# A two-layer recurrent decoder: four dense and two mixer weight slots, and sample states cast one unit earlier

**Trace summary.** How to read it: one execution, slowest core, us unless ns; L and a number is a source line. 1 busy time by engine, 2 the same in 40 slices (tenths; PEclk the granted TensorE clock), 3 DMA queues, 4 the chain that set the end, 5 groups by cost and what they waited for, 6 DMA issues and landing times.

```text
span 2894.5 us, 46899 instructions; the slowest of 8 cores (2870.0 to 2894.5 us)
## 1 busy us (share of the span) xinstructions
PE 2165.5 (75%) x13392; PEld 1281.2 (44%) x13392; DVE 1628.3 (56%) x4478; ACT 1247.1 (43%) x3068; POOL 203.6 (7%) x381
## 2 busy tenths in 40 slices
PE   2538746897776798798797797887669876667877
PEld 1224423454444355355454454444335544444556
DVE  5646656476445555455567567465536455666543
ACT  3344444544433435435454454333534442445432
POOL 0000000000000000000000000000000100000000
PEclk8768877998888799899998898988769987778989
DMA  5666799664799644454444453555456547344445
GB/s 124 146 164 172 149 202 241 175 191 133 193 219 217 201 169 168 148 173 153 134 155 137 151 159 126 196 162 193 150 169 199 172 135 220 117 131 131 157 161 198
DMA packets 109559, 484.35 MB, mean 167 GB/s; under 512 B 13944, under 2 KB 48128, under 8 KB 61824
## 3 DMA queue, kind: packets, MB, share of 16 engines
q0 software_dynamic: 55824, 357.87, 44.4%
q1 hardware_dynamic: 53488, 123.48, 13.1%
HBM read 470.97 MB, written 82.44 MB: 191 GB/s over the span
## 4 chain that ended last, share of the span: by engine, by line
PE 56%; DVE 18%; DMA 10%; ACT 9%; issue 7%; DVEq 1%; SPq 1%; ACTq 0%; POOL 0%; POOLq 0%
PE pd L630 36%; PE pb L630 11%; DMA wd<-wD 3%; PE pd L641 2%; DMA keepD<-wd 2%; DVE hn L1559 2%; DMA h<-xT 1%; PE pb L821 1%; DVE Usf L1403 1%; DVE h L1920 1%; ACT junk L1252 1%; DMA wm<-keepM 1%; PE pt L845 1%; DVE h L1559 1%; PE po L833 1%
## 5 line engine op out<-in xcount | busy, mean ns | idle before, releaser
L630 PE MATMUL pd<-hn,wd 128*128 128x384 bf16 (+1 forms) x3840 | 716.2, 339 | 105.1 <-DVE hn L1559 38.1
L630 PE MATMUL pd<-hid,wd 128*128 128x384 bf16 (+1 forms) x3072 | 516.9, 325 | 59.2 <-DVE hid L1943 39.6
L630 PEld LDWEIGHTS pd<-hn,wd 128*128 128x128 bf16 x3840 | 390.8, 104 | 377.4 <-issue 192.1
L630 PEld LDWEIGHTS pd<-hid,wd 128*128 128x128 bf16 x3072 | 303.1, 100 | 246.4 <-issue 90.5
L1362 ACT ACTIVATE rl<-pd 128x384 bf16<-128x384 f32 (+1 forms) x384 | 177.5, 479 | 330.6 <-PE pd L630 221.7
L630 PE MATMUL pb<-hn,wm 128*128 128x384 bf16 (+1 forms) x1344 | 254.8, 336 | 79.2 <-DVE hn L1559 27.0
L1943 DVE TENSOR_TENSOR hid<-rl 128x384 bf16<-128x384 bf16 (+1 forms) x384 | 127.8, 345 | 238.6 <-ACT rl L1362 218.8
L1920 DVE TENSOR_TENSOR h<-h,pd 128x384 f32<-128x384 f32 (+1 forms) x288 | 149.1, 529 | 189.2 <-PE pd L630 140.4
L2428 POOL DMA_DIRECT2D wd<-keepD x210 | 111.3, 530 | 1488.0 <-PE pd L630 979.3
L630 PEld LDWEIGHTS pb<-hn,wm 128*128 128x128 bf16 x1344 | 134.7, 102 | 180.2 <-issue 118.1
L630 PE MATMUL pb<-wm,hn 128*128 128x512 bf16 x816 | 191.2, 389 | 12.8 <-DVE ekm L1627 5.4
(11 more groups left out here) (369 smaller groups left out, 2944.0 us busy)
## 6 DMA issues: line engine op xcount, KB each, us to landing
wd<-keepD POOLq DMA_DIRECT2D x200, 1024.0 KB, 6.1
wm<-keepM POOLq DMA_DIRECT2D x65, 1024.0 KB, 6.4
wd<-wD POOLq DMA_DIRECT2D x40, 1024.0 KB, 14.3
keepD<-wd SPq DMA_DIRECT2D x40, 1024.0 KB, 14.6
wm<-wM POOLq DMA_DIRECT2D x13, 1024.0 KB, 11.8
keepM<-wm SPq DMA_DIRECT2D x13, 1024.0 KB, 11.8
h<-xT SPq DMA_DIRECT2D x40, 192.0 KB, 5.8
yT<-h SPq DMA_DIRECT2D x40, 192.0 KB, 2.7
```

The costliest lines, as they stand in the source:

```text
L630: pe.matmul(ps[0:m], wt[k], src[k], start=(k == 0), stop=(k == nk - 1)).then_inc(*P.up())
```

**Timings so far.**

| what | number |
|---|---|
| time, median of 3 (lowest to highest) | 2897.08 us (2896.87 to 2996.48) |
| profiled execution: time, span of its slowest core | 2896.0 us, 2894.5 us |
| busy: TensorE, VectorE, ScalarE | 75%, 56%, 43% |
| chain that ended last: TensorE, VectorE, DMA, ScalarE | 56%, 18%, 10%, 9% |
| DMA engines' share, 340 to 506 us and 800 to 940 us | 0.98, 1.00 |
| DMA engines' share, 226 to 340 us and 700 to 800 us | 0.70, 0.80 |
| TensorE waits for `wd<-wD`, `wd<-keepD`, `wm<-keepM` | 26.0, 6.2, 9.8 us |

**Reference program.**

```
h = x
for i in range(DEPTH):                      # DEPTH = 2
    hn = rmsnorm(h, prm['norm_mix'][i])
    if i % 2 == 0:
        out, *st = ab_mixer(hn, pos, conv_s[j], C_s[j], n_s[j], m_s[j], ret_s[j], ...)
    else:
        out, *st = cd_mixer(hn, lb_all[i], hgrn_s[j], s5r_s[j], s5i_s[j], ...)
    h = h + out
    hn = rmsnorm(h, prm['norm_ff'][i])
    h = h + matmul(square(relu(matmul(hn, prm['w_ff1'][i]))), prm['w_ff2'][i])
    gate = sigmoid(matmul(rmsnorm(h, prm['norm_ple'][i]), prm['w_ple_gate'][i]))
    h = h + gate * matmul(p[i], prm['w_ple_proj'][i])
y = rmsnorm(h, prm['norm_final'])

# the state step of retention, in chunks of c tokens
o = einsum('bhtd,bhde->bhte', qc, S) * inter + einsum('bhts,bhse->bhte', ..., vc)
S = cdecay * S + einsum('bhsd,bhse->bhde', kc * kdecay, vc)
```

**Patch.** The two rings get four and two slots in place of three and three, with their counters. Ahead of x's arrival GpSimd now issues one mixer load, and one more after it, in place of three after it; at the first dense refill it issues four loads. In the sample block the cast of a state half is done in the `s` unit before the one that reads it (the first in unit `a`), and so is the spreading of q. Retention's state update is scaled on VectorE, no longer on ScalarE.

```diff
-        w_in = {"D": [counter("wd_in%d" % i, 16) for i in range(3)], "M": [counter("wm_in%d" % i, 16) for i in range(3)]}
+        w_in = {"D": [counter("wd_in%d" % i, 16) for i in range(4)], "M": [counter("wm_in%d" % i, 16) for i in range(2)]}
...
-        wslot = {"D": [sb_("wd%d" % i, [128, 4096], BF16) for i in range(3)], "M": [sb_("wm%d" % i, [128, 4096], BF16) for i in range(3)]}
+        wslot = {"D": [sb_("wd%d" % i, [128, 4096], BF16) for i in range(4)], "M": [sb_("wm%d" % i, [128, 4096], BF16) for i in range(2)]}
...
                         if smp:
                             held["kh", t % 2] = ("Us", kind, 3, 1, 1, 1)
+                            spread_q(kind, t, 0)
+                            cast_states(kind, 0, 0)
...
                     elif what == "s":
-                        if half == 0:
...
-                            act.copy(qz[:].rearrange("p (j x) -> p j x", x=136)[:, :, 0:8],
-                                     qk[:, hh, t * 128:(t + 1) * 128].rearrange("p (j l) -> p j l", l=8)).then_inc(*A.up())
...
-                        act.copy(states(Usb, half, E), states(Ufour, ubuf(hh, half), E)).then_inc(*A.up())
...
-                        if kind == "r":
-                            act.wait_ge(*at("Us_sum", kind, hh, half))
-                            act.activation(states(Ufour, ubuf(hh, half), E), states(Ufour, ubuf(hh, half), E), AF.Copy, scale=math.exp(8 * LG[hh])).then_inc(*A.up())
-                            mark(A, "Us_new", kind, hh, half)
+                        n = 2 * hh + half
+                        if n < 7:
+                            cast_states(kind, (n + 1) // 2, (n + 1) % 2)
+                        if half == 1 and hh < 3:
+                            spread_q(kind, t, hh + 1)
...
+            def spread_q(kind, t, hh):
+
+                if "qz" in held:
+                    act.wait_ge(*at(*held["qz"]))
+                act.wait_ge(*at("qz_zero"))
+                act.copy(qz[:].rearrange("p (j x) -> p j x", x=136)[:, :, 0:8],
+                         SETS[kind][0][:, hh, t * 128:(t + 1) * 128].rearrange("p (j l) -> p j l", l=8)).then_inc(*A.up())
+                mark(A, "qz", kind, hh)
+                held["qz"] = ("Os", kind, hh, 1)
+
+            def cast_states(kind, hh, half):
+
+                E = 129 if kind == "m" else 128
+                act.wait_ge(*at("state", kind, hh, half))
+                if ("Usb", half) in held:
+                    act.wait_ge(*at(*held["Usb", half]))
+                act.copy(states(Usb, half, E), states(Ufour, ubuf(hh, half), E)).then_inc(*A.up())
+                mark(A, "Usb", kind, hh, half)
+                held["Usb", half] = ("Os", kind, hh, half)
...
-                        mark(V, "Us_sum", kind, hh, half)
-                        if kind != "r":
+                        if kind == "r":
+                            dve.wait_ge(*V.own())
+                            dve.tensor_scalar(S, S, math.exp(8 * LG[hh]), None, ALU.mult).then_inc(*V.up())
+                        else:
...
-            rings = {"D": Ring("D", 3), "M": Ring("M", 3)}
+            rings = {"D": Ring("D", 4), "M": Ring("M", 2)}
...
                     if name == "rg" and b == 0:
-                        for _ in range(3):
+                        for _ in range(4):
                             refill("D")
...
+            refill("M")
             pool.wait_ge(*at("h", 0, "nmix0", 7))
-            for _ in range(3):
-                refill("M")
+            refill("M")
```

More of the change, by code:

```diff
@@ L421, in build @@
         x_in = [counter("x_in%d" % i, 16) for i in range(2)]
-        w_in = {"D": [counter("wd_in%d" % i, 16) for i in range(3)], "M": [counter("wm_in%d" % i, 16) for i in range(3)]}
-        w_kept = {"D": [counter("wd_kept%d" % i, 16) for i in range(3)], "M": [counter("wm_kept%d" % i, 16) for i in range(3)]}
+        w_in = {"D": [counter("wd_in%d" % i, 16) for i in range(4)], "M": [counter("wm_in%d" % i, 16) for i in range(2)]}
+        w_kept = {"D": [counter("wd_kept%d" % i, 16) for i in range(4)], "M": [counter("wm_kept%d" % i, 16) for i in range(2)]}
         bc_in = [counter("bc_in%d" % i, 16) for i in range(2)]
@@ L1220, in back @@
                     elif what == "s":
-                        if half == 0:
-                            if "qz" in held:
-                                act.wait_ge(*at(*held["qz"]))
-                            act.wait_ge(*at("qz_zero"))
-                            act.copy(qz[:].rearrange("p (j x) -> p j x", x=136)[:, :, 0:8],
-                                     qk[:, hh, t * 128:(t + 1) * 128].rearrange("p (j l) -> p j l", l=8)).then_inc(*A.up())
[L1227 to L1231, removed]
-                        act.copy(states(Usb, half, E), states(Ufour, ubuf(hh, half), E)).then_inc(*A.up())
-                        mark(A, "Usb", kind, hh, half)
-                        held["Usb", half] = ("Os", kind, hh, half)
-                        if kind == "r":
-                            act.wait_ge(*at("Us_sum", kind, hh, half))
-                            act.activation(states(Ufour, ubuf(hh, half), E), states(Ufour, ubuf(hh, half), E), AF.Copy, scale=math.exp(8 * LG[hh])).then_inc(*A.up())
-                            mark(A, "Us_new", kind, hh, half)
+                        n = 2 * hh + half
[3 more added lines that the diff above has]
+                            spread_q(kind, t, hh + 1)
                     elif what == "c":
@@ L1858, in back @@
                                 mark(V, "free", "Bb", "Us", kind, hh, half, grp, pair)
-                        mark(V, "Us_sum", kind, hh, half)
-                        if kind != "r":
+                        if kind == "r":
+                            dve.wait_ge(*V.own())
+                            dve.tensor_scalar(S, S, math.exp(8 * LG[hh]), None, ALU.mult).then_inc(*V.up())
+                        else:
                             dcol = (decbc if kind == "m" else hdec)[:, hh, 8 + 8 * half:16 + 8 * half]
                             tt(S, S, dcol.unsqueeze(2).broadcast_to([128, 8, E]), ALU.mult)
-                            mark(V, "Us_new", kind, hh, half)
+                        mark(V, "Us_new", kind, hh, half)
                         if kind == "m" and hh == 3 and half == 1:
```

**Estimate beforehand.** It took full DMA engines in block 0, TensorE's cast waits in the sample block and mixer-weight loads as what counts. 20 and 20 us off, 18 and 25 on: about 3 us slower, 2900 us, between 2850 and 2950.

**Outcome.** New time over old: 1.0119, so slower.

The changed kernel is 1.2% slower: the ratio to the kernel before is 1.0119, with a 95% interval of 1.0096 to 1.0141. On the kernel before this is about 34.5 us (0.0119 x 2897). Five executions of each gave medians of 3051.71 and 2996.48 us, but in three of the five of each the cores of one die were granted a lower clock; such executions are left out of the ratio, and such cores out of the table of the experiments, and without them the two kernels took 2932.84 to 2935.04 and 2896.87 to 2897.08 us.

A forecast was written before the change was run, and what follows sets the result against it.

The forecast's parts named there:

- 40 us of gains: Whole kernel: 20 us off from the fourth dense slot in block 0, 20 us off from earlier casts in the sample block.
- 43 us of losses: Mixer ring cut to two slots: 18 us on in the steady blocks, 25 us on in block 0.
- a fourth dense slot lets one more weight be ready, 20 us off the path: Block 0: about one more weight ready as each full-DMA stretch begins, 10 us for each layer, 20 us saved.
- full DMA engines add no rate: Block 0: DMA engines at 0.98 and 1.00 in two stretches, so a fourth dense slot adds no rate there.
- Mixer stalls, 43 us in sum: Layer fronts with two mixer slots: stalls of about 18 us in the steady blocks, 10 and 15 us in block 0.
- the 25 us that were foreseen for block 0: Block 0 mixer stalls: 10 us in layer 0, its last weight now behind four dense loads, and 15 us in layer 1.
- the rest was put at 18 us: Steady blocks' mixer stalls: 2 to 3 us in each layer-0 front, 1 to 2 in each layer-1 front, about 18 us.
- the median of 6.4 us that the prediction counted with: Steady blocks: a mixer load takes 6.4 us to land, while consecutive mixer weights come free 5.2 us apart.
- The early first load "saves nothing": Kernel start: issuing one mixer load ahead of x saves nothing, since the first projection waits for the norm.
- Casts of states, 20 us: Sample block: TensorE's 32.8 us of waits for state casts should go; 20 us counted as saved.
- VectorE did stand next in line: Sample block: VectorE's updates, now with retention's scaling, stand next in line, so 20 us is counted of 32.8.

**Why the prediction was wrong.**

The prediction said no change, about 2900 us, as 40 us of gains against 43 us of losses. The kernel became about 34.5 us slower, inside the range of 2850 to 2950 us, but not the unchanged time that was forecast. The losses came to some 52 to 66 us, and the gains to some 18 to 23.

The main cause of the loss is the third mixer slot that was given away. Taking it away alone, with nothing put in its place, made the kernel before 1.85% slower, some 54 us (47 without its longest execution); putting both rings back in the changed kernel made it 0.36% faster than before, 45 us better than the changed kernel. With two slots a mixer weight is issued only when the weight two places ahead of it is used up, one weight later than with three. In block 0, and in the fronts of block 1, that moves its load behind dense loads that had come after it. All these loads go out from GpSimd in one order: the last mixer weight of layer 0 was issued at 151.75 us, behind four dense loads, and TensorE waited 23.23 us for it; a weight of block 1's second layer came behind dense loads, too, and cost 17.17 us, where the kernel before had waited 9.79 us in the same front. TensorE's waits for mixer weights rose from 9.8 to 80.8 us in all. The Trainium skill says, in "DMA: Bandwidth & Descriptors", section "Two DMAs through the same engine are not ordered", that descriptors within one queue of one DMA engine start in order, though pipelined; the trace agrees in that the mixer's loads arrive late where dense loads were issued ahead of them, 24 us after issue at 752.64 us against a median of 6.2 us.

Point by point:

- **The step that failed: "a fourth dense slot lets one more weight be ready, 20 us off the path".** No gain was measured: two kernels that differ in the fourth slot alone took 1.0185 and 1.0181 of the time before, and two more 1.012 and 1.0131, in each pair the one with the fourth slot named second; 20 us would be 0.007. The prediction was right that full DMA engines add no rate. It then counted the earlier weight as pure gain. That weight's own load takes its turn on the same engines and in the same queue: with it TensorE got the last mixer weight of block 0's first layer 7.6 us later. The dense stage behind gave this back only for a while: at the work that starts at 410 us in the kernel before, the kernel with four slots is 3.5 us ahead of the one with three, at 480 us 5.5 us behind. Without the other changes, TensorE's waits for dense weights in block 0 fell from 33.4 to 9.1 us with the fourth slot, but those for mixer weights and for S5 coefficients rose, from 35.9 to 39.5 and from 6.7 to 17.2 us. Where the remaining 10 us or so of that relief went was not traced. Full engines and the shared queue are the likely reason that the slot brings nothing; no run isolates them.
- **Mixer stalls, 43 us in sum:** the mechanism was right, the size too small. Taken away alone, the slot cost 47 to 54 us. In the trace of that kernel block 0 and the fronts of block 1 have cost 27 us by 932 us, near the 25 us that were foreseen for block 0; the rest was put at 18 us and came to 32: about 9 in the steady blocks 2 and 3, and 23 in the last two, where no more was expected than in the steady ones. About 9 of these 23 are one stall, in the first front of block 4. There the load took 16.9 us, not the median of 6.4 us that the prediction counted with, while three loads of sample states that SyncE had just issued were under way and the DMA engines were 0.94 busy.
- **The early first load "saves nothing":** it costs. The first norm began at 36.14 us with it and at 28.69 us with the load put back behind x. In the traces the kernel with the load put back stays 7 to 12 us ahead to the end; the measured times are 5 us apart, with intervals that overlap.
- **Casts of states, 20 us:** right. With four and two slots in both, the kernel with the early casts measured 1.0101 and the one without 1.0181, 23 us apart; with three and three slots the trace shows 18.8 us gained in the sample block. TensorE waited 32.8 us for the casts before; now it waits 19.6 us for `vz`, 8.0 before, so VectorE did stand next in line. The earlier casts and the scaling moved to VectorE were measured only together.

The measured parts add up within their spread: 47 to 54 us for the mixer slot, nothing for the dense one, 5 to 12 us for the early load, 18 to 23 us back for the casts. That is 29 to 48 us in sum, against 34.5 us measured (28 to 41 by its interval).

**What to carry to other kernels.**

Where several rings are refilled from one queue, a ring's depth sets not only how far ahead it loads but also ahead of which other loads it stands; taking a slot from the ring whose loads are needed soonest can put them behind loads that could wait. Price a shallower ring by the time that a load takes where the DMA engines are full (16.9 to 42 us here), not by its median (about 6 us for later blocks). A ring deeper by one brought nothing here, where the DMA engines were already full: count its extra load as traffic in front of everything issued after it. Something loaded "beside" the first input shares the DMA engines with it and can delay the first instruction, here by 7 to 8 us.

**What was not expected of the hardware.**

A single 1,024 KB slot, loaded with a cast beside x and the constants, delayed x from 11.99 to 21.44 us and the constants from 14.91 to 23.28 us, although it was issued by GpSimd, and x and the constants by SyncE. With this load alone put back behind x they arrived at 12.79 and 15.84 us. From 5 to 21 us the DMA engines' share was 1.00. Whether the cast has a part in the delay was not tested. The Trainium skill, "DMA: Bandwidth & Descriptors", section "Issuing engines are not separate DMA queues", says that transfers issued by different engines run on the same 16 DMA engines and interleave; the trace agrees, with these 8 to 9 us.
